# Gathering the later experts' tokens from high and low parts split once, with the tables moved by 64 bytes

**Trace summary.** How to read it: one execution, slowest core, us unless ns; L and a number is a source line. 1 busy time by engine, 2 the same in 40 slices (tenths; PEclk the granted TensorE clock), 3 DMA queues, 4 the chain that set the end, 5 groups by cost and what they waited for, 6 DMA issues and landing times.

```text
span 2088.6 us, 29232 instructions
## 1 busy us (share of the span) xinstructions
PE 1956.6 (94%) x9196; PEld 1613.7 (77%) x9196; DVE 1639.9 (79%) x2173; ACT 1138.5 (55%) x1616; POOL 36.1 (2%) x47
## 2 busy tenths in 40 slices
PE   2999999989899999999999999988899999789998
PEld 1987888867688888888888888766778888677886
DVE  6988886757798888888888989896676669666554
ACT  1434444443677767776776777654444444545443
POOL 2000000000000000000000000000000000000000
PEclk9999999977899999999999999987699999779999
DMA  8867996545599999999999999947368875735662
GB/s 297 328 242 265 342 357 196 146 153 180 188 359 333 359 329 368 328 365 327 349 346 341 354 338 354 346 159 215 120 211 267 272 234 151 238 116 177 213 217 74
DMA packets 368361, 551.08 MB, mean 264 GB/s; under 512 B 35715, under 2 KB 292998, under 8 KB 368230
## 3 DMA queue, kind: packets, MB, share of 16 engines
q1 hardware_dynamic: 365280, 547.81, 77.3%
q10 hardware_dynamic: 2118, 1.46, 0.2%
q0 software_dynamic: 832, 0.30, 0.1%
HBM read 548.39 MB, written 1.08 MB: 263 GB/s over the span
## 4 chain that ended last, share of the span: by engine, by line
PE 83%; DVE 10%; ACT 3%; issue 3%; DMA 1%; POOL 0%; DVEq 0%; ACTq 0%; POOLq 0%
PE ps L401 23%; PE ps L403 23%; PE ps L402 23%; PE ps L877 3%; PE ps L866 2%; DVE units_low L396 2%; PE ps L1046 2%; PE ps L931 2%; DVE mod_acc L1546 1%; PE ps L728 1%; PE ps L854 1%; DVE x_tokens L1573 1%; ACT prob L1239 1%; DVE x_normed L1572 1%; DMA mod_in<-in_mod_w 1%
## 5 line engine op out<-in xcount | busy, mean ns | idle before, releaser
L396 DVE TENSOR_TENSOR units_low<-raw_units,units_high 128x1024 fp32r<-128x1024 f32 (+2 forms) x840 | 983.0, 1220 | 121.9 <-ACT units_high L392 115.7
L392 ACT ACTIVATE units_high<-raw_units 128x1024 fp32r<-128x1024 f32 (+2 forms) x840 | 845.0, 1058 | 244.3 <-PE ps L403 232.8
L401 PE MATMUL ps<-units_high,hT_high 128*128 128x512 f32 (+2 forms) x1576 | 624.1, 396 | 4.3 <-DVE act L1642 2.9
L402 PE MATMUL ps<-units_low,hT_high 128*128 128x512 f32 (+2 forms) x1576 | 621.3, 394 | 0.0
L403 PE MATMUL ps<-units_high,hT_low 128*128 128x512 f32 (+2 forms) x1576 | 621.0, 394 | 0.0
L401 PEld LDWEIGHTS ps<-units_high,hT_high 128*128 128x128 f32 (+1 forms) x1576 | 297.4, 189 | 75.8 <-DVE act L1642 3.6
L403 PEld LDWEIGHTS ps<-units_high,hT_low 128*128 128x128 f32 (+1 forms) x1576 | 297.2, 189 | 68.3
L402 PEld LDWEIGHTS ps<-units_low,hT_high 128*128 128x128 f32 (+1 forms) x1576 | 297.4, 189 | 67.5 <-issue 0.2
L401 PE MATMUL ps<-units_high,aT_high 128*128 128x512 f32 x632 | 259.6, 411 | 1.1 <-DVE qkT L1783 0.6
L403 PE MATMUL ps<-units_high,aT_low 128*128 128x512 f32 x632 | 249.1, 394 | 0.0
L402 PE MATMUL ps<-units_low,aT_high 128*128 128x512 f32 x632 | 248.8, 394 | 0.0
(11 more groups left out here) (273 smaller groups left out, 1486.9 us busy)
## 6 DMA issues: line engine op xcount, KB each, us to landing
raw_units<-in_moe_w_gate SPq DMA_DIRECT2D x352, 256.0 KB, 4.0
raw_units<-in_moe_w_up SPq DMA_DIRECT2D x352, 256.0 KB, 4.7
raw_units<-in_moe_w_down SPq DMA_DIRECT2D x176, 512.0 KB, 4.9
mod_in<-in_mod_w SPq DMA_DIRECT2D x96, 512.0 KB, 5.5
mod_in<-in_w_mod SPq DMA_DIRECT2D x96, 512.0 KB, 5.0
raw_units<-in_w_gu SPq DMA_DIRECT2D x176, 256.0 KB, 3.3
raw_units<-in_w_down SPq DMA_DIRECT2D x44, 512.0 KB, 4.2
raw_units<-in_w_in SPq DMA_DIRECT2D x32, 512.0 KB, 7.2
```

Of the source, the lines that this page charges most:

```text
L392: eng.activation(whi[:rows, n % H, 0:width], raw[:rows, n % R, 0:width], ACT.Copy).then_inc(f.hi, 1)
L396: eng.tensor_tensor(low[:rows, n % R, 0:width], raw[:rows, n % R, 0:width], whi[:rows, n % H, 0:width].bitcast(F32), ALU.subtract).then_in ...
L401: pe.matmul(dst, ah, bh, start=start, stop=False, **kw)
L402: pe.matmul(dst, ah, bl, start=False, stop=False, **kw)
```

**Starting point.**

- median of 3 runs: 2092.23 us (2088.57 to 2094.39)
- the profiled execution's own time: 2090.75 us
- span of the profile: 2088.6 us
- TensorE (PE) busy: 1956.6 us, 94%
- VectorE (DVE) busy: 1639.9 us, 79%
- ScalarE (ACT) busy: 1138.5 us, 55%
- bytes moved: 551.08 MB, mean 264 GB/s
- chain that ended last, by engine: PE 83%, DVE 10%, ACT 3%, issue 3%, DMA 1%

**Computes.**

```python
def modulated_residual(x, c, g, w_mod, b_mod, fn):
    shift, scale, gate = ada_params(c, w_mod, b_mod)
    h = rms_norm(x, g) * (1 + scale) + shift
    return x + gate * fn(h)

def swiglu(h, w_gate, w_up, w_down):
    return (jax.nn.silu(h @ w_gate) * (h @ w_up)) @ w_down

def moe_swiglu(h, w_router, w_gate, w_up, w_down):
    logits = jnp.einsum('bsd,de->bse', h, w_router, preferred_element_type=jnp.float32)
    top_val, top_idx = lax.top_k(logits, TOP_K)          # TOP_K = 2, N_EXPERTS = 8
    top_w = jax.nn.softmax(top_val, axis=-1)
    gates = jnp.sum(jax.nn.one_hot(top_idx, N_EXPERTS, dtype=jnp.float32) * top_w[..., None],
                    axis=-2).astype(h.dtype)
    out = jnp.zeros_like(h)
    for e in range(N_EXPERTS):
        out = out + gates[..., e:e + 1] * swiglu(h, w_gate[e], w_up[e], w_down[e])
    return out
```

**Change tried.** Later experts' tokens are gathered from two float32r tensors, `tokh` and `tokl`, the high and low parts of `xn`. They are made once, during the first expert, by two ScalarE copies and two VectorE subtractions of 128 x 1024. `gather` then makes 16 one-pass products from each part, 128 columns wide: the high ones into banks 2 and 3, the low ones into banks 5 and 7. ScalarE copies the first to `hTh`, VectorE copies the second to `hTl` in two halves, and neither waits for the other. `hot` is now float32r. The first gather stays in float32 (`gather_whole`). The constant `C_I8` is dropped, since `C_IO` holds the same numbers, and `gate_bc` is allotted 16 more float32 per partition, so everything allotted after it lies 64 bytes further on.

```diff
--- before.py
+++ after.py
@@ -73,9 +73,9 @@
 V_NORM, V_C, V_CONV, V_GA, V_GF, V_GG, V_ROWS = 0, 32, 48, 72, 88, 104, 120
 
 
-C_ID, C_ONE, C_LT, C_IO, C_I8, C_FREQ, C_COS, C_SIN = 0, 128, 256, 384, 512, 520, 552, 616
-C_ST = 680
+C_ID, C_ONE, C_LT, C_IO, C_ST, C_FREQ, C_COS, C_SIN = 0, 128, 256, 384, 512, 520, 552, 616
 C_W = 696
+PHASE = 16
 
 
 def ffn_order():
@@ -140,7 +140,6 @@
     c[:, C_ONE:C_ONE + P] = 1.0
     c[:, C_LT:C_LT + P] = np.triu(np.ones((P, P)), 1)
     c[:, C_IO:C_IO + P] = np.arange(P)
-    c[:, C_I8:C_I8 + E] = np.arange(E)
     c[0:2 * E, C_ST:C_ST + E] = np.concatenate([np.eye(E), np.eye(E)])
     c[:, C_FREQ:C_FREQ + 32] = np.float32(10000.0) ** (-np.arange(0, HD, 2, dtype=np.float32) / HD)
     freq = np.float32(10000.0) ** (-np.arange(0, 32, 2, dtype=np.float32) / 32)
@@ -191,7 +190,8 @@
     act = sb("act", [P, T, FW])
     aTh = sb("aT_high", [P, 2, FK, S], F32R)
     aTl = sb("aT_low", [P, 2, FK, S], F32R)
-    gate_bc = sb("gate_bc", [P, D])
+    gate_room = sb("gate_bc", [P, D + PHASE])
+    gate_bc = gate_room[:, 0:D]
     mod_ab = sb("mod_ab", [P, 2, 2, DC])
     mod_acc = sb("mod_acc", [P, 3 * D])
     mod_in = sb("mod_in", [P, MOD_SLOTS, MOD_W])
@@ -239,7 +239,9 @@
     macc = ex("moe_sum", [P, T, D])
     yh = ex("y_high", [P, D], F32R)
     yl = ex("y_low", [P, D], F32R)
-    hot = ex("gather_hot", [P, T, P])
+    hot = ex("gather_hot", [P, T, P], F32R)
+    tokh = ex("tokens_high", [P, T, D], F32R)
+    tokl = ex("tokens_low", [P, T, D], F32R)
     hotT = ex("scatter_hot", [P, S], F32R)
     hf = ex("hT_whole", [P, DC, S])
     rank = ex("ranks", [P, T, 2 * E + 1])
@@ -315,6 +317,7 @@
     s_now = sem("rank_gate_copied")
     s_rw, s_rwh, s_rws = sem("router_in_s"), sem("router_high_s"), sem("router_split_s")
     s_hb, s_hbe = sem("h_back_in_psum"), sem("h_tokens_ready")
+    s_tkh, s_tkl = sem("tokens_high"), sem("tokens_low")
     s_haw = sem("hT_whole_by_scalar")
     s_lge, s_lgt = sem("logits_by_expert_out"), sem("logits_by_token_in_psum")
     s_lg, s_le, s_lex, s_msk, s_rk, s_flag = (sem(n) for n in (
@@ -1038,16 +1041,27 @@
         pe.matmul(ps[:, 0, 0:E], ones, m0, start=True, stop=False)
         pe.matmul(ps[:, 0, 0:E], ones, m1, start=False, stop=True).then_inc(s_rk, 1)
 
-        def gather(value, halves=False):
-
-            pe.wait_ge(s_hot, value)
+        def gather_whole():
+
+            pe.wait_ge(s_hot, 1)
             for c in range(DC):
                 for t in range(T):
                     last = pe.matmul(ps[:, 2 + c // 4, (c % 4) * P:(c % 4 + 1) * P], xn[:, t, c * P:(c + 1) * P],
-                                     hot[:, t, :], start=t == 0, stop=t == T - 1)
-                if halves and c == DC // 2 - 1:
+                                     hot[:, t, :].bitcast(F32), start=t == 0, stop=t == T - 1)
+                if c % 4 == 3:
                     last.then_inc(s_gat, 1)
-            last.then_inc(s_gat, 1)
+
+        def gather(it):
+
+            pe.wait_ge(s_tkl, 2)
+            pe.wait_ge(s_hTe, it + 2)
+            pe.wait_ge(s_hot, it + 2)
+            for tokens, banks in ((tokh, (2, 3)), (tokl, (5, 7))):
+                for c in range(DC):
+                    for t in range(T):
+                        last = pe.matmul(ps[:, banks[c // 4], (c % 4) * P:(c % 4 + 1) * P],
+                                         tokens[:, t, c * P:(c + 1) * P], hot[:, t, :], start=t == 0, stop=t == T - 1)
+                last.then_inc(s_gat, 1)
 
         def scatter(t, yl_value, macc_value):
 
@@ -1063,7 +1077,7 @@
             last.then_inc(s_scat, 1)
 
         pe.wait_ge(s_hbe, 2)
-        gather(1, halves=True)
+        gather_whole()
         pe.wait_ge(s_flag, 1)
         more = pe.value_load(flag[0:1, 0:1], min_val=0, max_val=1)
 
@@ -1076,12 +1090,12 @@
 
             def hot_T():
                 for t in range(T):
-                    last = pe.transpose(ps[:, 7, t * P:(t + 1) * P], hot[:, t, :], ident)
+                    last = pe.transpose(ps[:, 7, t * P:(t + 1) * P], hot[:, t, :].bitcast(F32), ident)
                 last.then_inc(s_hTp, 1)
 
-            swiglu(fa, N_MOE, STEPS, 1, it, first=[(s_xel, it + 2), (fa.act, STEPS + STEPS * it)],
+            swiglu(fa, N_MOE, STEPS, 1, it, first=[(s_xeh, it + 2), (s_xel, it + 2), (fa.act, STEPS + STEPS * it)],
                    hooks={("after_T", 1): scat0, ("after_T", 2): scat1, ("after_T", 3): hot_T,
-                          ("before_T", STEPS): lambda: gather(it + 2)})
+                          ("before_T", STEPS): lambda: gather(it)})
 
         expert(0)
         with pe.Fori(1, E) as it:
@@ -1092,6 +1106,7 @@
         with pe.Else():
             pe.nop()
         done = E + E * more
+        pe.wait_ge(s_xeh, done + 2)
         pe.wait_ge(s_xel, done + 2)
         pe.wait_ge(s_hTe, done + 1)
         pe.wait_ge(s_macc, 1 + 2 * done)
@@ -1361,8 +1376,13 @@
         ac.wait_ge(s_flag, 1)
         more = ac.value_load(flag[0:1, 0:1], min_val=0, max_val=1)
 
-        def xe_high(v):
-            ac.wait_ge(s_gat, v + 1)
+        def tokens_high():
+            ac.wait_ge(s_hbe, 2)
+            for t in range(T):
+                ac.activation(tokh[:, t, :], xn[:, t, :], ACT.Copy).then_inc(s_tkh, 1)
+
+        def xe_high(it):
+            ac.wait_ge(s_gat, 2 * it + 3)
             ac.activation(hTh[:, 0:DC, 0:P], ps[:, 2:4, :].rearrange("p a (c s) -> p (a c) s", c=4), ACT.Copy)\
                 .then_inc(s_xeh, 1)
 
@@ -1378,10 +1398,12 @@
                 ac.activation(hotT[:, :], ps[:, 7, 0:S], ACT.Copy).then_inc(s_hTe, 1)
 
             def gathered():
-                xe_high(it + 2)
-
-            swiglu(fa, N_MOE, STEPS, 1, it, skip=AHEAD if isinstance(it, int) else 0,
-                   hooks={3: hotT_out, STEPS: gathered}, opening=lambda: y_high(it))
+                xe_high(it)
+
+            hooks = {3: hotT_out, STEPS: gathered}
+            if isinstance(it, int):
+                hooks[5] = tokens_high
+            swiglu(fa, N_MOE, STEPS, 1, it, skip=AHEAD if isinstance(it, int) else 0, hooks=hooks, opening=lambda: y_high(it))
 
         def y_high(done):
 
@@ -1911,7 +1933,7 @@
             chain[0] += T
             ve.wait_ge(dch, chain[0])
 
-        i8 = table[:, C_I8:C_I8 + E][:, None, :].broadcast_to((P, T, E))
+        i8 = table[:, C_IO:C_IO + E][:, None, :].broadcast_to((P, T, E))
         each_tile(lambda t: ve.max(rt[:, 2, t, :], rt[:, 1, t, :]))
         each_tile(lambda t: ve.max_index(ridx[:, t, :], rt[:, 2, t, :], rt[:, 1, t, :]))
         link(ve.tensor_copy(rt[:, 3, :, :], ridx[:, :, :]))
@@ -1934,10 +1956,18 @@
         ve.tensor_scalar(flag[0:1, 0:1], small[0:1, 10:11], P + 0.5, None, ALU.is_gt).then_inc(s_flag, 1)
         lows(fa, N_MOE, 0, 3)
 
-        def xe_low(v):
-            ve.wait_ge(s_xeh, v + 1)
-            ve.tensor_tensor(hTl[:, 0:DC, 0:P], ps[:, 2:4, :].rearrange("p a (c s) -> p (a c) s", c=4),
-                             hTh[:, 0:DC, 0:P].bitcast(F32), ALU.subtract).then_inc(s_xel, 1)
+        def tokens_low():
+            for t in range(T):
+                ve.wait_ge(s_tkh, t + 1)
+                ve.tensor_tensor(tokl[:, t, :], xn[:, t, :], tokh[:, t, :].bitcast(F32), ALU.subtract)\
+                    .then_inc(s_tkl, 1)
+
+        def xe_low(it):
+            ve.wait_ge(s_gat, 2 * it + 4)
+            for half in range(2):
+                last = ve.tensor_copy(hTl[:, 4 * half:4 * half + 4, 0:P],
+                                      ps[:, 5 + 2 * half, :].rearrange("p (c s) -> p c s", c=4))
+            last.then_inc(s_xel, 1)
 
         for half in range(2):
             ve.wait_ge(s_xeh, half + 1)
@@ -1979,9 +2009,12 @@
                                             ALU.is_equal)
                 last.then_inc(s_hot, 1)
 
-            swiglu(fa, N_MOE, STEPS, 1, it, skip=AHEAD if isinstance(it, int) else 0,
-                   hooks={1: lambda: add_scattered(0, 1 + 2 * it), 2: lambda: add_scattered(1, 2 + 2 * it),
-                          3: next_hot, STEPS: lambda: xe_low(it + 2)}, opening=lambda: y_low(it))
+            hooks = {1: lambda: add_scattered(0, 1 + 2 * it), 2: lambda: add_scattered(1, 2 + 2 * it),
+                     3: next_hot, STEPS: lambda: xe_low(it)}
+            if isinstance(it, int):
+                hooks[6] = tokens_low
+            swiglu(fa, N_MOE, STEPS, 1, it, skip=AHEAD if isinstance(it, int) else 0, hooks=hooks,
+                   opening=lambda: y_low(it))
 
         def y_low(done):
 
```

**Outcome.** The kernel needs nearly the same time, 0.22% more.

The changed kernel took 2094.47 us (median of 20 runs, 2091.63 to 2097.36), the kernel before 2091.76 us (20 runs, 2085.69 to 2094.39). The ratio is 1.0022, with a 95% interval of 1.0014 to 1.0029: slower by 2.9 to 6.1 us, 4.6 in the middle.

The account below looks back on a forecast made before the run. The prediction took TensorE to bound the experts. Eight gathers, each 1.5 us shorter, gave about 12 us less, with the rest hardly counting and the 64-byte move at zero: 2080 us, range 2066 to 2123.

Parts of the forecast that it names:

- each of eight gathers would fall from 3.57 us to 2.1: Token gathers on TensorE: 32 one-pass products replace 16 float32 ones, 1.5 us less each, about 12 us in all.
- within 0.3%: Outcome case of nearly unchanged kernel time, chance 0.14, beside 0.62 for faster and 0.24 for slower.
- TensorE sets the pace among the experts, and what leaves its queue comes off the end: Experts: TensorE busy 100.00 of 100.00 us, so savings there shorten the kernel if VectorE and weight stream follow.
- A one-pass product 128 columns wide takes 0.065 us: Changed gather on TensorE: pace taken from two 128-wide transposes stepping in 0.13 us, giving 2.1 us a gather.
- Narrow float32r products might run at float32's 0.22 us: Strongest way to the slower side, in the gathers: 0.223 us a product, 3.6 us more per gather, near 2121 us.
- Splitting the tokens once, the new copies and the faster weight stream hardly count: First expert's split shows at most 1 us; copies behind gathers stay hidden; weights about 1.5% faster should hold.
- The 64-byte move is left at zero, as no row prices it: Shifted place of tensors behind gate_bc: may shift time either way, counted as zero.

**Why the prediction was wrong.**

It forecast 2080 us, 12 us less, for one reason: each of eight gathers would fall from 3.57 us to 2.1. The kernel became 0.22% slower, about 4.6 us, a case (within 0.3%) that it had given a chance of 0.14.

**The main cause of the measured time** is the 64-byte move of the weight slots, which are the moving operand of the 512-wide products that take most of TensorE's time. It lengthened the step from one 512-wide product to the next from 232.50 to 233.38 ns. Over 5,880 such steps that is 5.2 us; the 256- and 480-wide products give back 0.9 us (0.9 ns on 550 and 1.4 ns on 278), the shorter gathers at most 0.4. The sum, +3.9 us, lies within the measured 2.9 to 6.1. The kernel before with the move alone had a ratio of 1.0027 (1.0016 to 1.0038); the changed kernel with the move taken out had 0.9991 (0.9981 to 1.0001). With the slots moved and the tensors ahead of them left alone the ratio was 1.0024, with only the tensors behind the slots moved 1.0002.

Point by point:

- *TensorE sets the pace among the experts, and what leaves its queue comes off the end.* Right. It is busy for 100.00 of 100.00 us before and after, and with the slots 128 bytes further on, an expert took 98.22 us instead of 100.11 and the kernel 1.5% less.
- *A one-pass product 128 columns wide takes 0.065 us.* This step failed, and it carried the whole gain: 0.110 us was measured. The forecast took its pace from two 128-wide transposes behind the last gather of the kernel before, from the gap of 0.13 us between their recorded start (1349.54) and that of the next product (1349.67). But the product after that starts at 1349.99, 0.32 us on, where a steady step is 0.23: the record of the wide product behind the narrow ones begins some 0.09 us early. The timeline and then the chain of waits, which gives the same two transposes 0.115 us each:

```profile
1349.99 0.39 PE L402 MATMUL ps<-units_low,aT_high 128*128 128x512 f32 x1
```

```profile
1346.13 3.57 PE ps L1046 x32
1349.70 0.23 PE ps L931 x2
```

- *Why 0.110 and not 0.065.* Each of the 32 products needs another 128 stationary columns, and the load of these takes 0.11 us. In a kernel of bare float32r products, 192 and 128 columns both took 0.111 us with 128 stationary columns, and 128 columns took 0.060 us with 32. The old gather's 16 float32 products had 32 loads too, two each, at 0.112 us a load (24 float32 products in the bare kernel: 48 loads, 0.112 us each). So the change left the number of loads as it was, and 3.57 us became 3.52.
- *Narrow float32r products might run at float32's 0.22 us.* They did not: 0.110.
- *Splitting the tokens once, the new copies and the faster weight stream hardly count.* Right: with the new gather and no move, the experts stayed 100.11 us apart and the kernel took 2089.69 us, a ratio of 0.9991 that can't be told from 1. In the first expert, where the tokens are split, the changed kernel's TensorE was idle for 0.15 us between 600 and 646 us; before, it wasn't idle there. The stream has room too; it held 353 GB/s where the slots were moved by 128 bytes.
- *The 64-byte move is left at zero, as no row prices it.* That was the term that decided the outcome. It was left at its middle value because it was unknown, though it touched an operand of some 6,700 products on the critical engine, where one nanosecond each makes 6.7 us. No trace of the kernel before showed its size. That a 512-wide step of 232 ns was not at its floor came out only afterwards: with the slots 128 bytes further on the same products take 227 ns.

The range of 2066 to 2123 us held the time, but only since it had been stretched for a slow rate of 0.22 us for each narrow product, which never came. That it held is luck: the effect that decided the time was in neither of its sides.

**What to carry to other kernels.**

A product whose stationary operand changes each time costs at least the load of its columns, 0.11 us for 128 here, so fewer passes over a narrow moving operand save nothing while the loads stay as many; make the moving side wider or the loads fewer. On a kernel bound by TensorE, the start address of the moving operand is a setting of its own: shift it alone in steps of 64 bytes before judging any change that moves tensors about, and time such a change with the address put back. Take the pace of narrow products from a long run of them or from the chain of waits, not from the gap to the next wider record.

**What the runs showed of the hardware.**

The pace of one-pass float32r products depends on where the moving operand starts, with no other engine at work. For 512 columns it was 226.7 ns at one place, and 233.1, 229.0, 232.3 and 233.1 ns at 32, 64, 128 and 192 bytes past it. In the full kernel, moving 17 weight slots by 64 bytes cost 0.24% and moving them by 128 bytes gained 1.5%. The stationary operand's place seems to count too. With the weight slots where they were and moved by 64 and 128 bytes, 512-wide products, which stream them, took 232.5, 233.4 and 227.4 ns. The 256-wide products, which load them as the stationary operand and stream a tensor that stayed put, took 118.8, 117.9 and 120.1: they go the other way. No small kernel shifted the stationary operand by itself. The 480-wide products stream the slots, every second block of them from a start 1,920 bytes into the slot, and went from 218.4 to 217.0 with the move by 64 bytes. What in the chip causes this isn't settled; neither is whether each place counts by itself or in relation to the other operand's, since in each kind of product only one of the two was shifted, and no place between those named was tried.

The Trainium skill (TensorE: Matmul & The Clock Gate, "Back-to-back issue gap") gives N/2.4 + 2.5 ns for the isolated gap at full clock, 216 ns for 512 columns. No run here got there: float32r products stepped in 226.7 ns on average at the best place, 11 ns more.

In a stretch of products of 64 moving columns the clock fell to the lower of its two levels, 1.2 GHz (0.70 granted on average over 7.41 us), while TensorE was busy all the time. The steps there, which the weight load sets, went from 112 to 213 ns.
